# Wide and narrow experts of a mixture-of-experts layer: one after the other, or as two merged streams of column chunks

**Profile.** The page is one execution under the profiler, slowest core; times in us unless marked ns, Lnnn a source line. Parts: engine busy times, 40 slices in busy tenths (PEclk is TensorE's granted clock), DMA queues, the critical chain, the costliest instruction groups (busy, mean ns, idle before and its releaser), DMA issues.

```text
span 1541.6 us, 16842 instructions
## 1 busy us (share of the span) xinstructions
PE 1417.6 (92%) x6613; PEld 1020.3 (66%) x6613; DVE 817.4 (53%) x794; ACT 707.7 (46%) x773; POOL 38.5 (2%) x92
## 2 busy tenths in 40 slices
PE   8989999999898979999879999879998879999996
PEld 6775788888686657884237884227884237888874
DVE  4523554454452448972017872017872017888895
ACT  5443444334443426761016762016762016777773
POOL 2000000000000000000000000000000000000110
PEclk9979999999997979999999999999999999999998
DMA  9530855554352056999999989999989999999991
GB/s 342 197 110 1 292 172 190 193 189 164 111 194 110 1 191 244 356 325 382 410 403 374 407 327 377 411 403 374 405 327 376 405 403 380 410 335 373 396 402 69
DMA packets 148480, 444.39 MB, mean 288 GB/s; under 512 B 9454, under 2 KB 21612, under 8 KB 148396
## 3 DMA queue, kind: packets, MB, share of 16 engines
q1 hardware_dynamic: 146836, 438.24, 75.8%
q0 software_dynamic: 1440, 4.98, 0.8%
q10 hardware_dynamic: 120, 0.04, 0.0%
HBM read 439.30 MB, written 3.93 MB: 288 GB/s over the span
## 4 chain that ended last, share of the span: by engine, by line
PE 72%; DMA 13%; DVE 6%; ACT 5%; issue 2%; POOL 0%; DVEq 0%; POOLq 0%; SPq 0%; ACTq 0%
PE bank L750 70%; DMA ring<-in_moe_w_down_dram 5%; DMA ring<-in_moe_w_gate_dram 5%; DVE part_l L1687 4%; PE bank L753 3%; DMA ring<-in_moe_w_up_dram 3%; ACT part_h L1315 2%; DVE y L1687 0%; ACT junk L1324 0%; ACT xn L1315 0%; ACT prob L1509 0%; ACT probT L1315 0%; DVE xT L1691 0%; DVE gm L1692 0%; ACT in_h L1315 0%
## 5 line engine op out<-in xcount | busy, mean ns | idle before, releaser
L1687 DVE TENSOR_TENSOR part_l<-ring,part_h 128x2048 fp32r<-128x2048 f32 x252 | 573.5, 2289 | 241.0 <-ACT part_h L1315 239.5
L1315 ACT ACTIVATE part_h<-ring 128x2048 fp32r<-128x2048 f32 x252 | 481.1, 1918 | 252.0 <-PE bank L750 170.3
L750 PE MATMUL bank<-part_h,xh 128*128 128x512 f32 x784 | 316.2, 403 | 21.6 <-DVE part_l L1687 17.7
L750 PE MATMUL bank<-part_h,xl 128*128 128x512 f32 x784 | 309.0, 394 | 0.0
L750 PE MATMUL bank<-part_l,xh 128*128 128x512 f32 x784 | 308.9, 394 | 0.0
L750 PEld LDWEIGHTS bank<-part_h,xh 128*128 128x128 f32 x784 | 149.4, 191 | 62.9 <-DVE part_l L1687 29.7
L750 PE MATMUL bank<-part_h,hTh 128*128 128x512 f32 x392 | 157.8, 402 | 16.0 <-DVE part_l L1687 13.4
L750 PE MATMUL bank<-ring,xn 128*64 128x512 f32 (+1 forms) x768 | 154.9, 545 | 17.8 <-DMA ring<-in_moe_w_up_dram 8.8
L750 PEld LDWEIGHTS bank<-part_h,xl 128*128 128x128 f32 x784 | 149.2, 190 | 32.5
L750 PEld LDWEIGHTS bank<-part_l,xh 128*128 128x128 f32 x784 | 149.5, 191 | 29.1
L750 PE MATMUL bank<-part_l,hTh 128*128 128x512 f32 x392 | 155.5, 397 | 0.0
(11 more groups left out here) (287 smaller groups left out, 1181.2 us busy)
## 6 DMA issues: line engine op xcount, KB each, us to landing
ring<-in_moe_w_gate_dram SPq DMA_DIRECT2D x112, 1024.0 KB, 9.1
ring<-in_moe_w_up_dram SPq DMA_DIRECT2D x112, 1024.0 KB, 9.0
ring<-in_moe_w_down_dram SPq DMA_DIRECT2D x112, 1024.0 KB, 8.9
ring<-in_w_in_dram SPq DMA_DIRECT2D x7, 2048.0 KB, 8.0
ring<-in_dense_w_gate_dram SPq DMA_DIRECT2D x14, 1024.0 KB, 5.1
ring<-in_dense_w_up_dram SPq DMA_DIRECT2D x14, 1024.0 KB, 5.0
ring<-in_dense_w_down_dram SPq DMA_DIRECT2D x14, 1024.0 KB, 4.9
ring<-in_w_o_dram SPq DMA_DIRECT2D x4, 2048.0 KB, 7.7
```

Of the source, the lines that this page charges most:

```text
L750: return nc.tensor.matmul(o, lhsT, rhs, start=start, stop=stop)
L1315: return nc.scalar.activation(dst, src, ACT.Copy, scale=scale)
L1687: return nc.vector.tensor_tensor(o, a, b, op)
```

**Starting point.**

| what | before |
|---|---|
| time, median of 3 | 1537.59 us |
| the profiled execution's own time | 1543.35 us |
| its span in the profile | 1541.6 us |
| PE busy (matmul) | 1417.6 us, 92% |
| DVE busy | 817.4 us, 53% |
| ACT busy | 707.7 us, 46% |
| HBM read | 439.30 MB, 288 GB/s over the span |
| granted TensorE clock, mean | 0.966 |

**Reference program.**

```python
def swiglu(x, wg, wu, wd):
    return (jax.nn.silu(x @ wg) * (x @ wu)) @ wd

def moe_ffn(x, w_router, wg, wu, wd):
    ...
    logits = (xt @ w_router).astype(jnp.float32)
    top_v, top_i = lax.top_k(logits, TOP_K)            # TOP_K = 2
    w = jax.nn.softmax(top_v, axis=-1)
    gates = jnp.sum(jax.nn.one_hot(top_i, N_EXPERTS) * w[..., None], axis=1)
    for e in range(N_EXPERTS):                          # 8 experts, D_FF = 3584
        y = y + gates[:, e:e + 1] * swiglu(xt, wg[e], wu[e], wd[e])
```

**Change tried.** The places that take narrow experts are now 1, 4 and 6. The chunks of the wide experts form one list of 20, those of the narrow experts one of 12, and the two are merged in one fixed order of 32 steps; two wide steps can follow each other, two narrow ones never do. So a wide and a narrow expert are open at the same time: the wide output is summed in banks 4 and 5 as before, the narrow one in bank 7 (it was bank 4). The gather of a later expert's rows (from place 2 on; place 1 is gathered in step 0, in bank 7) is done in one go within a narrow step, in banks 1 and 3, which only wide steps use, and the wide step behind waits until those rows are copied out. The slot masks, the gathers and the transposed gates of the last expert are put at named steps. The four fetches of parked rows at the end have a buffer each, in tensors that are no longer needed, and their additions come after the loop over the pieces instead of within the last expert.

```diff
+    SLOTS, FEW = P, P // 2
+    NARROW = (False, True, False, False, True, False, True, False)
+    NARROWS = sum(NARROW)
+    WIDE_AT = [a for a in range(E) if not NARROW[a]]
+    NARROW_AT = [a for a in range(E) if NARROW[a]]
+    RANK_AT = WIDE_AT + NARROW_AT
+    MAX_OVER = 2 * SEQ // (SLOTS + 1)
+    assert len(NARROW) == E and not NARROW[0] and not NARROW[E - 1] and RANK_AT[0] == 0
+
+    wide_steps = [(a, c) for a in WIDE_AT for c in range(MC)]
+    narrow_steps = [(a, c) for a in NARROW_AT for c in range(MC)]
+    STEPS = [(narrow_steps if kind == "N" else wide_steps).pop(0)
+             for kind in "WNWNWWNW" "WNWNWWNW" "WNWNWWNW" "WNWNWNWW"]
+    assert len(STEPS) == M and STEPS[0] == (0, 0) and STEPS[M - 1] == (E - 1, MC - 1)
+    STEP_OF = {step: m for m, step in enumerate(STEPS)}
+    STEP_CHUNK = [MOE_CHUNKS[c] for _, c in STEPS]
+    STEP_NARROW = [NARROW[a] for a, _ in STEPS]
+    assert [a for a, c in STEPS if c == MC - 1] == list(range(E))
...
-    NARROW = (False, True, False, True, False, True, False, False)
-    NARROWS = sum(NARROW)
-    RANK_AT = [a for a in range(E) if not NARROW[a]] + [a for a in range(E) if NARROW[a]]
...
+    def outs_before(a):
+
+        return max([e + 1 for e in range(a) if NARROW[e] == NARROW[a]], default=0)
...
-        fetched = xT[:, :, :].rearrange("p k t -> p (k t)").rearrange("p (b n) -> p b n", b=NB)
+        fetched = [xT[:, 0:KT // 2, :].rearrange("p k t -> p (k t)"), xT[:, KT // 2:, :].rearrange("p k t -> p (k t)"),
+                   w_ukv[:, :, :].rearrange("p l n -> p (l n)"), wsT[:, :, :].rearrange("p g n -> p (g n)")]
...
-        GATES_AT = {MOE_AT[0, MC * e + 2, 1]: e for e in range(E)}
+        GATHER_STEP = {1: 0, 2: 3, 3: 6, 4: 9, 5: 14, 6: 19, 7: 22}
+        GATHER_AT = {(last_piece(1, m) if e > 1 and NARROW[e] else MOE_AT[1, m, 1]): e for e, m in GATHER_STEP.items()}
+        SLOTS_AT = {MOE_AT[0, 0, 1]: 1, MOE_AT[0, 1, 3]: 2, last_piece(1, 3): 3, last_piece(1, 6): 4,
+                    MOE_AT[0, 11, 1]: 5, last_piece(1, 14): 6, MOE_AT[0, 20, 1]: 7}
+        GATES_STEP = STEP_OF[NARROW_AT[-1], MC - 1]
+        GATES_AT = MOE_AT[1, GATES_STEP, 0]
...
-        FETCH_ADD_AT = {MOE_AT[part, MC * (E - 1) + 2, i]: 2 * part + i // 2 for part in (0, 1) for i in (1, 3)}
-        GATHER_AT = {at: (e + 1, r) for e in range(E - 1)
-                     for r, at in enumerate((MOE_AT[1, MC * e + 2, 1], MOE_AT[2, MC * e + 1, 1]))
-                     if r < (1 if NARROW[e + 1] else 2)}
...
+        def gather_bank(e, r):
+
+            return bank[6 + r if e == 0 else 7 if e == 1 else 1 + 2 * r]
...
-                past(pool, m_comb, n - NB + 1)
-                pool.indirect_dma_start(out=fetched[:, b, :], out_offset=None, in_=parked,
+                pool.indirect_dma_start(out=fetched[n], out_offset=None, in_=parked,
...
-                if e and r == 0 and NARROW[e - 1]:
-                    pe.wait_ge(m_xe, rounds_before(e))
-                elif e:
-                    pe.wait_ge(m_xl, rounds_before(e, low=True) + r)
+                if e == 1:
+                    pe.wait_ge(m_xl, rounds_before(1, low=True))
...
-                            last = mm(bank[7][:, k * FEW:(k + 1) * FEW], xs[:, b, k * P:(k + 1) * P],
+                            last = mm(gather_bank(e, 0)[:, k * FEW:(k + 1) * FEW], xs[:, b, k * P:(k + 1) * P],
...
-                    if i == 0 and m % MC == 0:
-                        pe.wait_ge(m_ye, e)
+                    if i == 0 and chunk == 0:
+                        past(pe, m_ye, outs_before(e))
...
-                            last = mm(bank[4][side * FEW:(side + 1) * FEW, :],
+                            last = mm(bank[7][side * FEW:(side + 1) * FEW, :],
...
+                        for g, at in GATHER_STEP.items():
+                            if g > 1 and at == m - 1:
+                                if NARROW[g]:
+                                    pe.wait_ge(m_xe, rounds_before(g + 1))
+                                else:
+                                    pe.wait_ge(m_xl, rounds_before(g + 1, low=True))
+                        if m == GATES_STEP + 1:
+                            pe.wait_ge(m_ggT, 1)
...
-                if j in GATES_AT and GATES_AT[j] == E - 1:
+                if j == GATES_AT:
                     turn_gates_last()
                 if j in GATHER_AT:
-                    gather_expert(*GATHER_AT[j])
+                    for r in range(1 if NARROW[GATHER_AT[j]] else 2):
+                        gather_expert(GATHER_AT[j], r)
...
-                if p in FETCH_ADD_AT:
-                    add_fetched(FETCH_ADD_AT[p])
-                if p in GATES_AT and GATES_AT[p] < E - 1:
-                    e = GATES_AT[p]
-                    dve.wait_ge(m_xep, rounds_before(e + 1))
-                    slots(e + 1, place[:, :], m_gm)
+                if p in SLOTS_AT:
+                    e = SLOTS_AT[p]
+                    dve.wait_ge(m_xep, rounds_before(e))
+                    slots(e, place[:, :], m_gm)
                 if j in WIDE_N and EARLY <= j:
                     split_moe(j)
+            for n in range(2 * NB):
+                add_fetched(n)
```

More of the change, by code:

```diff
@@ L77, in hybrid_trunk @@
             for part in (0, 1):
-                MOE_ORDER += [(part, m, i) for i in range(MOE_CHUNKS[m % MC][1] // (W // 2))]
+                MOE_ORDER += [(part, m, i) for i in range(STEP_CHUNK[m][1] // (W // 2))]
         if m:
-            MOE_ORDER += [(2, m - 1, i) for i in range(MOE_CHUNKS[(m - 1) % MC][1] // (W // 2))]
+            MOE_ORDER += [(2, m - 1, i) for i in range(STEP_CHUNK[m - 1][1] // (W // 2))]
     assert len(MOE_ORDER) == E * PIECES
@@ L84, in last_piece @@
     def last_piece(part, m):
-        return MOE_AT[part, m, MOE_CHUNKS[m % MC][1] // (W // 2) - 1]
-    SLOTS, FEW = P, P // 2
-    NARROW = (False, True, False, True, False, True, False, False)
-    NARROWS = sum(NARROW)
-    RANK_AT = [a for a in range(E) if not NARROW[a]] + [a for a in range(E) if NARROW[a]]
-    MAX_OVER = 2 * SEQ // (SLOTS + 1)
-    assert len(NARROW) == E and not NARROW[0] and not NARROW[E - 1] and RANK_AT[0] == 0
-    MOE_NARROW = [NARROW[m // MC] for _, m, _ in MOE_ORDER]
+        return MOE_AT[part, m, STEP_CHUNK[m][1] // (W // 2) - 1]
+    MOE_NARROW = [STEP_NARROW[m] for _, m, _ in MOE_ORDER]
     WIDE_J = [j for j in range(len(MOE_ORDER)) if not MOE_NARROW[j]]
@@ L99, in turns_before @@
     def turns_before(m, low=False):
-        return sum((1 if NARROW[i // MC] else MOE_CHUNKS[i % MC][1] // W) for i in range(m)
-                   if not (low and NARROW[i // MC]))
+        return sum((1 if STEP_NARROW[i] else STEP_CHUNK[i][1] // W) for i in range(m)
+                   if not (low and STEP_NARROW[i]))
     def rounds_before(a, low=False):
@@ L476, in halves @@
         def halves(m):
-            return MOE_CHUNKS[m % MC][1] // W
+            return STEP_CHUNK[m][1] // W
         def turn_at(m, half):
@@ L486, in hybrid_trunk @@
         TURN_AT = {turn_at(m, half): (m, half) for m in range(M)
-                   for half in range(1 if NARROW[m // MC] else halves(m))}
-        GATES_AT = {MOE_AT[0, MC * e + 2, 1]: e for e in range(E)}
-        ROWS_KNOWN_AT = MOE_AT[0, 1, 1]
-        FETCH_ADD_AT = {MOE_AT[part, MC * (E - 1) + 2, i]: 2 * part + i // 2 for part in (0, 1) for i in (1, 3)}
-        GATHER_AT = {at: (e + 1, r) for e in range(E - 1)
-                     for r, at in enumerate((MOE_AT[1, MC * e + 2, 1], MOE_AT[2, MC * e + 1, 1]))
-                     if r < (1 if NARROW[e + 1] else 2)}
+                   for half in range(1 if STEP_NARROW[m] else halves(m))}
+        GATHER_STEP = {1: 0, 2: 3, 3: 6, 4: 9, 5: 14, 6: 19, 7: 22}
[4 more added lines that the diff above has]
+        GATES_AT = MOE_AT[1, GATES_STEP, 0]
+        ROWS_KNOWN_AT = MOE_AT[0, 1, 1]
+        for e, m in GATHER_STEP.items():
+            assert m < STEP_OF[e, 0] and (e == 1 or STEP_NARROW[m])
+            if e > 2 and not NARROW[e]:
+                assert STEP_OF[WIDE_AT[WIDE_AT.index(e) - 2], MC - 1] < m
+            if e > 1 and NARROW[e]:
+                assert STEP_OF[NARROW_AT[NARROW_AT.index(e) - 1], MC - 1] <= m
+        assert not any(STEP_NARROW[m] and STEP_NARROW[m + 1] for m in range(M - 1))
+        def gather_bank(e, r):
+            return bank[6 + r if e == 0 else 7 if e == 1 else 1 + 2 * r]
         SILU_AT = {last_piece(0, m): m for m in range(M)}
         MULT_AT = {last_piece(1, m): m for m in range(M)}
-        OUT_AT = {last_piece(2, MC * e + MC - 1): e for e in range(E)}
+        OUT_AT = {last_piece(2, STEP_OF[e, MC - 1]): e for e in range(E)}
         EARLY = PARTS
@@ L610, in load_experts @@
                 for j, (part, m, i) in enumerate(MOE_ORDER):
-                    a, (c, n) = m // MC, MOE_CHUNKS[m % MC]
-                    if a and (part, m, i) == (0, MC * a, 0):
+                    a, (c, n) = STEPS[m][0], STEP_CHUNK[m]
+                    if a and (part, m, i) == (0, STEP_OF[a, 0], 0):
```

(71 more changed lines are left out.)

**Forecast.** PE was taken to bound wide experts and the DMA narrow ones; mixing them lowers 921 us to a DMA floor of 860 us. At 395 to 405 GB/s about 45 us of that arrives: 1493 us, between 1477 and 1517.

**After the run.** New time over old: 0.9762, so faster.

The kernel took 1503.72 us after the change (median of four runs, 1501.11 to 1506.57) against 1537.9 us before (median of four). The ratio is 0.9762 with a 95% interval of 0.9737 to 0.9787: faster by 2.4%, about 36 us. The profiled execution took 1502.87 us, with a span of 1501.1 us. That of the kernel before was some 5 us above its median, so the two traces differ by 40 us.

A forecast was written before the change was run, and what follows sets the result against it.

The forecast's parts named there:

- The bound: PE in wide experts, the DMA in narrow ones: Mixture-of-experts part: DMA sets 64-slot stretches at 411 and 410 GB/s; PE sets 128-slot ones, busy 39.83 and 40.00 of 40 us.
- The floor is about 60 us lower, both limits being close: Mixture-of-experts part: merged, PE needs about 840 us and the DMA 860 us, against 921 us today.
- The gain is the merge's alone: Expert stream: PE's spare time in narrow pieces pays for its excess in wide ones; gain near 45 us.
- The mean rate of 395 to 405 GB/s: Expert weight loads: mean DMA rate after the change, below the 410 GB/s of the floor because some stalls remain.
- Passages from narrow to wide: Expert stream: about 24 instead of three; each can cost PE a 3.24 us split wait, then matmuls at 0.66 us.
- the worst case: Expert stream: all 24 passages cost 3.24 us and about 1.7 us of slow matmuls, 118 us; about 1575 us; slower 0.07.
- Nothing for the end: Kernel end: four row additions after the loop, beside PE's last products, were counted as no gain.

**Why the prediction was right in direction, and which of its terms were mis-sized.**

The kernel became faster by 2.4%, 36 us; 45 us had been forecast, at 1493 us in a range of 1477 to 1517. Two causes were measured. The larger is the merge of wide and narrow steps: with the changed kernel's steps put back expert after expert, and all else of the change kept, it took 1529.68 us (ratio to before 0.9923, against 0.9762), so the merge is worth about 25 us. The smaller is that the gathers left the wide experts: the old kernel with three gathers and their slot masks moved into narrow experts, and nothing else, took 1524.97 us (0.9883). From there to the changed kernel it is another 19 us, for the merge and the rest. The two do not add up exactly, so the merge is worth 19 to 25 us and the gathers 12 to 18. A merged kernel with the gathers left in wide steps was not tried.

- *The bound: PE in wide experts, the DMA in narrow ones.* Right on the whole. With the steps unmerged, a wide stretch has PE busy 20.00 of 20 us at 364 GB/s, and a narrow one has PE at 32.65 of 40 us and the DMA at 410 GB/s. But the prediction also read 399 GB/s in a wide stretch as a fall of the DMA, and the DMA share there is 1.02, about as full as in narrow stretches. Over a whole wide expert the DMA is below its best all the same: in one that held a gather, 44 MB in 122 to 124 us, some 358 GB/s.
- *The floor is about 60 us lower, both limits being close.* Right. With one product of three left out of the wide pieces, so that the DMA sets the pace, the changed kernel took 1479.88 us, 60 us less than the old kernel measured beside it; with the loads halved, so that PE does, 1469.38 us, 73 us less.
- *The gain is the merge's alone.* This step failed. The prediction counted the gathers as work of PE, beside 120 us for a wide expert (the mean of the last two, one of which already holds a gather), and saw no gain in their place. In the old kernel a gather in a wide expert cost about 5 us: PE worked 3.68 us on it, and ScalarE's queue was held for 4.37 us, with the splits that free ring places behind. Wide experts that held one took 122 to 124 us from first load to next expert's first load; with the gather moved, 118 to 119 us. The forecast of the time did not suffer, because it compared the floor with a total that had the gathers' cost in it: that is luck, as nothing in the prediction says that this cost would go.
- *The mean rate of 395 to 405 GB/s.* The interval held, its middle did not: 45 us stands for 402 GB/s (921 less 45 is 876 us for 352 MB), and the stream ran at 397, which is 887 us and a gain of 34. The missing 9 us are in this term.
- *Passages from narrow to wide may leave PE waiting, 24 of them instead of three, each with slow matmuls behind it.* The mechanism was right, the count before the change was wrong, and the worst case (118 us of waits and slow matmuls) was far off. The old kernel had six long waits for a split, two for each narrow expert, of 3.24 to 4.89 us; all its waits for splits in the expert layer made 30.6 us. The changed kernel has 19, 37.7 us in all. Eleven of them, 31.2 us, stand right behind the gate and up pieces of a narrow step, where PE at 1.8 us a piece overtakes the DMA; behind the down pieces of a narrow step the longest is 0.66 us. The slow matmuls did not multiply either. The granted clock fell to its lower level (1.2 GHz) in six places of the stream, each around the end of a wait for a split, for some 20 us in all (the window from 680 to 700 us reads 0.91); in the old kernel it was also in six places, for some 34 us. The mean clock of the stream rose from 0.98 to 0.99. So the passages cost PE some 7 us of waiting more than before, while its waits for pieces that had not landed fell from 34.5 to 0.9 us. The DMA still dips, to 370 GB/s in the window from 720 to 740 us, where PE is busy all the time and two wide steps follow each other. Whether such a dip comes from the two wide steps or from PE making up an earlier wait was not told apart.
- *Nothing for the end.* Right for the additions: the old kernel with the new end alone has the ratio 1.0004. From the last load issued to the end of the program it is 42 us instead of 39 in the traces; PE now waits 1.16 and 1.36 us for the splits of the last pieces, which it did not before.

The Trainium skill, DMA: Bandwidth & Descriptors, section Specifications, gives a fabric ceiling of 435 GB/s. No window here passes it; the best ones, with the DMA share full, show 409 to 412 GB/s. By that page's figure the 352 MB would need about 810 us, an estimate; the best rate of these traces makes it about 855.

**What to carry to other kernels.**

Where a kernel has stages with different limits, interleave them in pieces that the buffers can average over, as evenly as they can be spread: here eight wide steps left over at the end gave back some 7 us of the 36. Before that, look for small work of the limiting engine, like the gathers, that can be moved into a stage where another engine sets the pace; it cost three moved entries here and brought a third or more of the gain. When two limits are within a few per cent, expect each to lose a little to the other: alone they allowed 1480 and 1469 us, together 1504.

**What the hardware showed that was not expected.**

A stall of some 5 us hardly shows in PE's busy time: in the old kernel PE was busy 39.40 of the 40 us around the gather at 888 us, yet the loads paused for 7.5 us, since ScalarE's splits, which free the ring, stood in order behind its 4.37 us wait for the gathered rows. The DMA's share reads 0.92 there, and 340 GB/s; with the gather moved away, the same window reads 1.00 and 379 GB/s. A good part of the 5 us can be PE's own 3.68 us of work on the gather, which counts as busy. And loads for wide and narrow steps by turns cost the DMA next to nothing by themselves: 407 GB/s over 817 us with PE relieved, against 410 and 411 GB/s in narrow stretches before.
